# Second gate and seven taps of the convolution ahead of slab 6; retention heads' inverse deviations by a root and one Newton step

### What is the reference?

```python
def conv_module(a, b, conv_w, conv_b, ln_w, ln_b):
    u = a * jax.nn.sigmoid(b)
    y = lax.conv_general_dilated(u, conv_w[:, None, :], ..., feature_group_count=CONV_CH) + conv_b
    ...                                     # layer norm over the channels
    return jax.nn.silu(yn)

def head_group_mixer(h, positions, w_in, conv_w, conv_b, conv_ln_w, conv_ln_b, ret_gn_w, w_out):
    ca, cb, rq, rk, rv, rg = jnp.split(h @ w_in, cuts, axis=-1)
    y_conv = conv_module(ca, cb, conv_w, conv_b, conv_ln_w, conv_ln_b)
    y = retention(rq, rk, rv, positions)    # 8 heads of 64 values
    mu = jnp.mean(y, axis=-1, keepdims=True)
    var = jnp.mean(jnp.square(y - mu), axis=-1, keepdims=True)
    y = (y - mu) * lax.rsqrt(var + EPS) * ret_gn_w.reshape(RET_HEADS, RET_DV)
    y_ret = jax.nn.silu(rg) * y.reshape(B, S, RET_HEADS * RET_DV)
    return jnp.concatenate([y_conv, y_ret], axis=-1) @ w_out
```

### What does the change do?

- The second gate product, `gate_conv(1)`, stands before `lo(6)` instead of behind it, and a portion `conv(7)` is put behind it, also before `lo(6)`. No other portion is changed, so the last call has seven operations fewer.
- The retention heads' inverse deviations: ACT takes the root of the variance (`root`), and VectorE its reciprocal and one Newton step (`inverse_of_root`), whose factor of -0.5 goes into the multiplication that applies it. ACT's root stands behind `hi(23)`; a small root of a constant ahead of the second key block loads ACT's table. On VectorE `k_lo(1)` moves between the variance and the wait for the root.
- The helper `root` is used at the kernel's end too, with counts raised by one. `scales_on_diagonal` has a second factor of 1.0.

```diff
@@ -1353,6 +1353,11 @@
             hi(15)
             memory_split_hi(N_MEM2, mem2_h, range(4, KD))
 
+            def root(v, y, n):
+
+                act.wait_ge(sum_ready, n)
+                act.activation(y, v, ACT.Sqrt).then_inc(root_ready, 1)
+
             def keys(i, j, bank):
                 used_slab(i + j)
                 k = kT if i == I_K1 else k_split[1][0]
@@ -1375,8 +1380,10 @@
             hi(22)
             act.wait_ge(ry_centred, 1)
             act.activation(ry_sq[:, :, :], ry[:, :, :], ACT.Square).then_inc(ry_squared, 1)
+            act.activation(warm, ones[:, 0:1], ACT.Sqrt)
             keys(I_K2, 1, 1)
             hi(23)
+            root(r_var, r_y, 1)
             keys(I_K2, 2, 0)
             hi(24)
             keys(I_K2, 3, 1)
@@ -1683,8 +1690,7 @@
                 act.activation(xn[:, tb, lead:], xn[:, tb, lead:], ACT.Copy, scale=ny[:, tb:tb + 1]).then_inc(out_tail, 1)
 
             def last_root(tb):
-                act.wait_ge(sum_ready, tb + 1)
-                act.activation(ny[:, tb:tb + 1], nv[:, tb:tb + 1], ACT.Sqrt).then_inc(root_ready, 1)
+                root(nv[:, tb:tb + 1], ny[:, tb:tb + 1], tb + 2)
 
             act.activation(warm, ones[:, 0:1], ACT.Sqrt)
             last_square(0, 0)
@@ -1723,6 +1729,14 @@
                     after(dve.scalar_tensor_tensor(t, t, -0.5, v, ALU.mult, ALU.mult))
                     after(dve.scalar_tensor_tensor(y, t, 1.5, y, ALU.add, ALU.mult))
 
+            def inverse_of_root(v, y, t, n):
+
+                dve.wait_ge(root_ready, n)
+                after(dve.reciprocal(y, y))
+                after(dve.tensor_tensor(t, y, y, ALU.mult))
+                after(dve.tensor_tensor(t, t, v, ALU.mult))
+                after(dve.scalar_tensor_tensor(y, t, -3.0, y, ALU.add, ALU.mult))
+
             def memory_split_lo(n, hi_t, lo_t, ks=range(KD)):
 
                 for k in ks:
@@ -1748,9 +1762,9 @@
                 after(dve.tensor_scalar(nv, sq_sum[:, 2 * use:2 * use + 2], 1.0 / D, EPS, ALU.mult, ALU.add))
                 rsqrt(nv, r, nt)
 
-            def scales_on_diagonal(r):
+            def scales_on_diagonal(r, times=1.0):
                 for tb in range(TB):
-                    dve.tensor_scalar(diag[:, tb, :], ident[:, :], r[:, tb:tb + 1], None, ALU.mult).then_inc(diag_ready, 1)
+                    dve.tensor_scalar(diag[:, tb, :], ident[:, :], r[:, tb:tb + 1], times, ALU.mult, ALU.mult).then_inc(diag_ready, 1)
 
             def row_of_scales(n):
 
@@ -1867,8 +1881,9 @@
             scaled_gate(0)
             scaled_gate(1)
             gate_conv(0)
+            gate_conv(1)
+            conv(7)
             lo(6)
-            gate_conv(1)
             conv(6)
             lo(7)
             conv(8)
@@ -1950,13 +1965,14 @@
             dve.sem_inc(ry_centred, 1)
             lo(22)
             conv(2)
-            k_lo(1)
             dve.wait_ge(ry_squared, 1)
             all_heads = [x[:, :, :].rearrange("p t (g e) -> p (t g) e", e=RET_DV) for x in (ry, ry_sq)]
             after(dve.tensor_reduce(r_var, all_heads[1], AX_X, ALU.add))
-            after(dve.tensor_scalar(r_var, r_var, 1.0 / RET_DV, EPS, ALU.mult, ALU.add))
-            rsqrt(r_var, r_y, r_t)
-            after(dve.tensor_tensor(all_heads[0], all_heads[0], r_y.unsqueeze(2).broadcast_to([P, 2 * RET_HEADS, RET_DV]), ALU.mult))
+            dve.tensor_scalar(r_var, r_var, 1.0 / RET_DV, EPS, ALU.mult, ALU.add).then_inc(sum_ready, 1)
+            k_lo(1)
+            inverse_of_root(r_var, r_y, r_t, 1)
+            after(dve.scalar_tensor_tensor(all_heads[0], all_heads[0], -0.5, r_y.unsqueeze(2).broadcast_to([P, 2 * RET_HEADS, RET_DV]),
+                                           ALU.mult, ALU.mult))
             dve.wait_ge(rg_ready, 2)
             dve.tensor_tensor(ry[:, :, :], ry[:, :, :], rgs[:, :, :], ALU.mult).then_inc(ry_ready, 1)
             lo(23)
@@ -2367,7 +2383,7 @@
             def inverse_root(tb):
 
                 v, y, t = (x[:, tb:tb + 1] for x in (nv, ny, nt))
-                dve.wait_ge(root_ready, tb + 1)
+                dve.wait_ge(root_ready, tb + 2)
                 after(dve.reciprocal(y, y))
                 after(dve.tensor_scalar(t, v, y, y, ALU.mult, ALU.mult))
                 after(dve.scalar_tensor_tensor(y, t, -3.0, y, ALU.add, ALU.mult))
```

### Where does the old version spend its time?

How to read it: one execution, slowest core, us unless ns; L and a number is a source line. 1 busy time by engine, 2 the same in 40 slices (tenths; PEclk the granted TensorE clock), 3 DMA queues, 4 the chain that set the end, 5 groups by cost and what they waited for, 6 DMA issues and landing times.

```text
span 910.9 us, 12835 instructions
## 1 busy us (share of the span) xinstructions
PE 902.3 (99%) x5160; PEld 788.7 (87%) x5160; DVE 661.3 (73%) x920; ACT 503.8 (55%) x584; POOL 22.2 (2%) x68
## 2 busy tenths in 40 slices
PE   9999999999999999999999999999999999999997
PEld 9888998889888888888888988888899888888886
DVE  6799999987577666656967997656686676565665
ACT  6797435665555444445656758744464654544444
POOL 3300010000000000000000000000000000000000
PEclk9999999999999999999999999999999999999999
DMA  9646565454356565554755445455553455656551
GB/s 354 250 158 230 180 198 185 139 185 140 93 185 187 194 197 197 192 185 153 237 188 182 159 168 182 153 176 187 172 185 102 142 184 192 195 194 197 188 185 47
DMA packets 101248, 164.38 MB, mean 180 GB/s; under 512 B 2704, under 2 KB 71056, under 8 KB 101072
## 3 DMA queue, kind: packets, MB, share of 16 engines
q1 hardware_dynamic: 100528, 161.71, 53.6%
q0 software_dynamic: 528, 1.84, 0.7%
q10 hardware_dynamic: 144, 0.16, 0.1%
HBM read 162.65 MB, written 1.05 MB: 180 GB/s over the span
## 4 chain that ended last, share of the span: by engine, by line
PE 83%; DVE 14%; ACT 1%; issue 1%; DMA 1%; SPq 0%; DVEq 0%; ACTq 0%
PE ps L643 18%; PE ps L606 17%; PE ps L607 16%; PE ps L608 16%; PE ps L647 9%; DVE c_acc L1862 5%; DVE w_lo L1716 4%; PE ps L734 1%; PE ps L854 1%; DVE mem_l L1731 1%; DMA head_raw<-in_head 1%; PE ps L857 0%; DVE s_dec L1904 0%; PE ps L771 0%; PE ps L823 0%
## 5 line engine op out<-in xcount | busy, mean ns | idle before, releaser
L1716 DVE TENSOR_TENSOR w_lo<-w_ring,w_hi 128x2048 fp32r<-128x2048 f32 x146 | 333.4, 2288 | 113.6 <-ACT w_hi L1224 112.8
L1224 ACT ACTIVATE w_hi<-w_ring 128x2048 fp32r<-128x2048 f32 x146 | 278.6, 1911 | 89.1 <-DMA w_ring<-in_w_in 27.0
L643 PE MATMUL ps<-xx,w_hi 128*128 128x512 f32 x720 | 171.8, 391 | 0.3
L643 PEld LDWEIGHTS ps<-xx,w_hi 128*128 128x128 f32 x720 | 133.3, 188 | 27.4 <-issue 0.7
L606 PE MATMUL ps<-w_hi,xx 128*128 128x512 f32 x304 | 120.2, 395 | 0.0
L608 PE MATMUL ps<-w_hi,xx 128*128 128x512 f32 x304 | 118.5, 390 | 0.0
L607 PE MATMUL ps<-w_lo,xx 128*128 128x512 f32 x304 | 118.5, 390 | 0.0
L647 PEld LDWEIGHTS ps<-xx,w_lo 128*128 128x128 f32 x720 | 92.3, 191 | 3.5
L647 PE MATMUL ps<-xx,w_lo 128*128 128x256 f32 x720 | 93.4, 283 | 0.0
L606 PE MATMUL ps<-w_hi,ff_h 128*128 128x512 f32 (+1 forms) x218 | 84.7, 389 | 0.0
L607 PE MATMUL ps<-w_lo,ff_h 128*128 128x512 f32 (+1 forms) x218 | 84.6, 388 | 0.0
(11 more groups left out here) (338 smaller groups left out, 1336.2 us busy)
## 6 DMA issues: line engine op xcount, KB each, us to landing
w_ring<-in_w_in SPq DMA_DIRECT2D x34, 1024.0 KB, 5.1
w_ring<-in_mlp_up_w SPq DMA_DIRECT2D x16, 1024.0 KB, 5.6
w_ring<-in_mlp_down_w SPq DMA_DIRECT2D x16, 1024.0 KB, 4.9
w_ring<-in_w_gate_ffn SPq DMA_DIRECT2D x11, 1024.0 KB, 5.3
w_ring<-in_w_up_ffn SPq DMA_DIRECT2D x11, 1024.0 KB, 5.4
w_ring<-in_w_down_ffn SPq DMA_DIRECT2D x11, 1024.0 KB, 4.9
w_ring<-in_xkv_w SPq DMA_DIRECT2D x8, 1024.0 KB, 5.6
w_ring<-in_w_out SPq DMA_DIRECT2D x8, 1024.0 KB, 4.8
```

Of the source, the lines that this page charges most:

```text
L643: pe.matmul(feat(bank + b), wh[:, k, b * P:(b + 1) * P], xx[:, k, :, :].rearrange("p e t -> p (e t)"), start=k == 0, stop=False)
L1224: act.activation(w_hi[:, s, :], w_ring[:, s, :], ACT.Copy).then_inc(hi_done, 1)
L1716: dve.tensor_tensor(w_lo[:, s, :], w_ring[:, s, :], w_hi[:, s, :].bitcast(F32), ALU.subtract).then_inc(lo_done, 1)
```

### How long did it take before?

| what | value |
|---|---|
| median of 3 runs | 913.22 us (912.92 to 915.23) |
| the profiled execution's own time | 913.02 us |
| its span in the profile | 910.9 us |
| TensorE (PE) busy | 902.3 us, 99% |
| VectorE (DVE) busy | 661.3 us, 73% |
| ScalarE (ACT) busy | 503.8 us, 55% |
| GpSimd (POOL) busy | 22.2 us, 2% |
| granted TensorE clock | 0.998 |

### What was predicted before the run?

TensorE was taken to set the time. Gains of 1.0 us, less 0.2 for the table load and 0.35 for GpSimd's delay, made about -0.4 us: 912.8 us, range 911.5 to 914.6 us.

### Faster or slower?

The edit hardly moved the run time (+0.16%).

The changed kernel is slower: 915.08 us median (914.36 to 917.3) beside 913.57 us for the kernel before in the same session (912.54 to 915.39), ratio 1.0016 with a 95% interval of 1.0009 to 1.0022. That is about 1.5 us, small but clear of the noise. Some runs of a kernel lie about 2 us above its others (3 of the 22 of the kernel before here and 8 of its 33 beside the experiments, 2 of 22 of the changed kernel, 4 of 10 with the change's first part alone, at most 1 of 11 in each other kernel), which weighs more in a ratio than in a median.

The account below looks back on a forecast made before the run.

Parts of the forecast that it names:

- GpSimd's delay: Memory tokens: taps slow GpSimd's chain, scales some 2 us late, TensorE stalls 0.7 us; even odds, 0.35 us on average.
- VectorE's gains: Ahead of the last two stalled slabs VectorE gains about 1 us; TensorE takes back 0.7 us there, 0.3 us earlier.
- the table load: Before the convolution's Silu ACT needs another table, 1.28 us; TensorE has about 1.1 us of slack, so 0.2 us may show.
- this delay carried on through ACT into VectorE's list: Strongest way to a slower kernel: through ACT's next high halves, 2 us with none of the gain, about 915.2 us.
- the gate's 0.6 us: Gate product fills VectorE's idle time before slab 6, so all work behind slab 6 comes 0.6 us earlier.
- The wait at the memory values: TensorE waits 0.4 us for the memory values' rest; about 0.3 us of it to be gained.
- the inverse root: Four steps (0.85 us) replace ten (2.1 us) behind slab 23's high half; application starts near 138.2 instead of 139.19 us.
- the 0.7 us that TensorE waited for low halves: Two TensorE waits at the last two stalled slabs; about 1 us gained ahead of them was to be enough.
- the ceiling: In the first 170 us TensorE can take back 1.1 us of waits and little more, whatever VectorE gains.

Follow-up runs that it names:

- the change's first part alone: The kernel before with the second gate product and seven taps ahead of slab 6, nothing of the root: 916.14 us, ratio 1.0031.

### Why was the prediction right and wrong?

The forecast was 912.8 us, no change beyond 0.3%, with 914.6 us as the upper bound. The measured kernel took 915.08 us, ratio 1.0016 (1.0009 to 1.0022): within 0.3% it was, but slower, and outside the range. About 0.35 us of the miss is the kernel before itself, 913.57 us in that session against 913.22 us. In the prediction's own terms, by the traces, up to the convolution's column sums: 1.7 us for GpSimd's delay where 0.35 stood; for VectorE's gains 0.4 us gained by the root and 0.5 us lost by the rest of the first part, where a gain of 1.0 stood; nothing for the table load, where 0.2 stood. That is 1.8 us more instead of 0.4 less. The medians show 1.5, and the 0.3 between them is in no term of the prediction: the time outside the span is 1.7 us in every kernel with the root part and 2.1 us in those without it, for a reason that stays open.

**Main cause.** VectorE's split of slab 7 caught GpSimd in the middle of its chain for the memory tokens' scales. One operation took 2.53 us instead of 0.32, ACT could scale the tokens only at 46.24 us instead of 43.03, and TensorE stalled 1.7 us ahead of their transposes. With three taps moved from behind slab 7 to ahead of it, so that the split came 1.0 us later and the chain was through 0.25 us before it, the operation took 0.32 us, the stall was gone, and the kernel took 912.66 us, ratio 0.9982 (0.9973 to 0.999) to the kernel before (913.41 us beside it). With the gate product and the taps alone, and nothing of the root, it took 916.14 us, ratio 1.0031.

**The step that failed: GpSimd's delay as an average.** The prediction saw this mechanism, gave it even odds, sized it at 0.7 us and put 0.35 us in its sum. It happened, and cost 1.7 us. Both the odds and the size could have been worked out from the trace of before. The split of slab 7 started there at 43.26 us, and the 0.6 us that the prediction took off put it at 42.66, while the chain ended at 43.00 even without being slowed: with the gate product moved and no taps, its last operation took 2.52 us. And scales "some 2 us late" are what it costs when the chain's last operation is caught. Counting shows that it would be an earlier one: beside taps an operation of the chain starts 0.39 us after the last one instead of 0.27. Four intervals at the slower pace are half a microsecond, which puts the chain one to two operations back when slab 7 is split, and whatever is left comes after the 2.3 us of the split. A delay that is either nothing or all should have given two cases with a time each, and the slower case made the likeliest one: the split came earlier and the chain later, with only 0.26 us between them in the kernel before. The prediction did name the way that came true, this delay carried on through ACT into VectorE's list, at 915.2 us, but left it outside its range. That the figure is so near is partly luck: it had 2 us with none of the gains, and the traces show 1.7 and 0.5 with 0.4 gained back.

**Also wrong: that the gate's 0.6 us would be kept.** The prediction had all of VectorE's work behind slab 6 come 0.6 us earlier and 0.3 us of it taken back by TensorE at the memory values. But VectorE's next splits wait for ACT, and ACT waited for GpSimd. The split of slab 8 waited 2.72 us, VectorE's list ran 2.5 us late when TensorE was only 2.0 us late, and with the first part alone the stretch from the memory tokens to the column sums of the convolution was 0.5 us longer than before. The wait at the memory values stayed at 0.4 us. Even with the split of slab 7 moved, slab 8 was split at 49.06 us (before: 49.05) and behind 0.5 us of waiting for ACT, which had begun with the memory tokens at 43.88 us instead of 43.03, behind the chain that the taps had slowed. In that stretch it was ACT that VectorE's list followed, and work taken off VectorE had nothing to give there.

**Right on VectorE, too large for TensorE: the inverse root.** Four steps instead of ten were to bring the application forward by 1 us and to end the 0.7 us that TensorE waited for low halves. Against the rest of VectorE's list the application came 1.3 us earlier, and 0.9 us in the kernel with the later split, where it waited 0.3 us for ACT's root. Those waits vanished, and the stretch up to the column sums shrank by 0.4 us. With this half alone the kernel took 913.09 us, ratio 0.9992 (0.9984 to 1.0001), which doesn't exclude no change. The waits in the list are those of the weight loads, which run ahead of the matmuls: the matmul behind the longer of them started 0.44 us behind the one ahead of it, where 0.23 is usual, so a wait of 0.5 us had cost only 0.2.

**Wrong, without weight: the table load.** 0.2 us were put in for ACT's table ahead of the Silu. The load took 1.28 us as forecast, but it began at 176.10 us, right behind the last high half and 2.9 us ahead of the Silu, in time in which ACT had nothing to do.

**Right: the ceiling.** TensorE had about 1 us of waits in the whole stretch, so no version could gain much. That held: by the traces no version gained more than 0.4 us there.

### What carries over to other kernels?

Idle time of one engine can be what lets another get through: before filling it, look who works in it, and where that chain must be when the next long operation starts. A cost that comes by a collision isn't to be averaged; work out from the rows on which side of the edge the new order falls, and if it is close, move the edge, as here with three taps. And work brought forward on an engine gains nothing where its next step waits for somebody else.

### What did the runs show of the hardware?

A VectorE subtraction of two SBUF tiles of 128x2048 holds a GpSimd operation on 128x2 numbers for as long as it lasts: 2.12, 2.22, 2.52 and 2.53 us for one that otherwise takes 0.19 to 0.32 us, and it ends within 0.1 us of VectorE's. VectorE's own time is the same with and without it (2.28 to 2.31 us). Beside the taps, 0.4 us each, the same operations take 0.30 to 0.38 us. The Trainium skill's page "SBUF — State Buffer", section "SBUF: two separate sides", describes a port pair shared by the two engines, held by one of them for a whole instruction, which VectorE takes also for operations with two SBUF inputs. The trace agrees on the subtraction and on the loser's full wait. The section gives the pair to whichever of the two starts first; by the recorded starts that doesn't come out here, for GpSimd's operation that took 2.53 us is recorded as starting at 42.89 us and the split that held it at 43.08.

So an operation that has begun isn't safe. GpSimd operations recorded as starting at 42.89 and 43.56 us, each of about 0.3 us alone, were held by splits that start at 43.08 and 43.74 us, so 0.18 to 0.19 us later. The same befell GpSimd's next operation, a cast of 128x256: begun at 43.07 us in the kernel before, 0.19 us ahead of the split, it took 2.73 us, and 0.53 us in the changed kernel, where no split was near. Operations that had ended 0.25 and 0.26 us ahead of the split (43.85 against 44.10, 43.00 against 43.26 us) got through; what happens with less between them isn't shown.

ACT's table load of 1.28 us does not always stand directly ahead of the activation that needs it. The one for the first Sigmoid, at 31.70 us in the kernel before, ran behind the wait for its input; the one for the Silu in the changed kernel ran 2.9 us ahead of it and cost nothing.
